# Neighbourhood attention on Trainium2: from units of one head to units of two heads by 512 queries

## The edit

A unit is now both heads by up to 512 queries, and a step has 7 units (two of context, five of local keys). For each key block the score products of head 0 and head 1 are issued one behind the other, from partitions 0 to 63 and 64 to 127, into two neighbouring banks. One addition puts the bias on both heads, one exponential takes both. The values products of a unit come two units later instead of one, head 0 before the fill piece and head 1 behind it. The output accumulators rotate over banks 4, 5 and 6, and all fill products (after the first five) use bank 7, so each waits for the eviction of the one before. The order of the evictions, reciprocals and divisions on ScalarE and VectorE is changed to fit. The part left out at the end counts semaphores of the loads anew.

```diff
@@ -91,35 +91,37 @@
 def att_units(i):
 
     r = 8 * i
-    ctx = [('ctx', 0, r, 8, 0), ('ctx', 1, r, 8, 512)]
+    ctx = [[('ctx', 0, r, 8, 0)], [('ctx', 1, r, 8, 0)]]
     if i == 0:
-        return [ctx,
-                [('E', 1, 0, 8, 0), ('F', 2, 0, 8, 512)],
-                [('F', 3, 0, 8, 0), ('E', 0, 0, 6, 512), ('E', 5, 7, 1, 896)],
-                [('E', 4, 5, 3, 0)]]
+        return ctx + [[('E', 1, 0, 8, 0)],
+                      [('F', 2, 0, 8, 0)],
+                      [('F', 3, 0, 8, 0)],
+                      [('E', 0, 0, 6, 0), ('E', 5, 7, 1, 384)],
+                      [('E', 4, 5, 3, 0)]]
     if i == 3:
-        return [ctx,
-                [('F', 12, 24, 8, 0), ('F', 13, 24, 8, 512)],
-                [('E', 14, 25, 7, 0), ('E', 15, 27, 5, 512), ('E', 10, 24, 2, 832)],
-                [('E', 11, 24, 4, 0)]]
-    return [ctx,
-            [('E', 4 * i + 1, r, 8, 0), ('E', 4 * i + 2, r + 1, 7, 512), ('E', 4 * i + 5, r + 7, 1, 960)],
-            [('E', 4 * i, r, 6, 0), ('E', 4 * i - 2, r, 2, 384), ('E', 4 * i + 3, r + 3, 5, 512),
-             ('E', 4 * i + 4, r + 5, 3, 832)],
-            [('E', 4 * i - 1, r, 4, 0)]]
+        return ctx + [[('F', 12, 24, 8, 0)],
+                      [('F', 13, 24, 8, 0)],
+                      [('E', 14, 25, 7, 0)],
+                      [('E', 15, 27, 5, 0), ('E', 10, 24, 2, 320)],
+                      [('E', 11, 24, 4, 0)]]
+    return ctx + [[('E', 4 * i + 1, r, 8, 0)],
+                  [('E', 4 * i + 2, r + 1, 7, 0), ('E', 4 * i + 5, r + 7, 1, 448)],
+                  [('E', 4 * i, r, 6, 0), ('E', 4 * i - 2, r, 2, 384)],
+                  [('E', 4 * i + 3, r + 3, 5, 0), ('E', 4 * i + 4, r + 5, 3, 320)],
+                  [('E', 4 * i - 1, r, 4, 0)]]
 
 
 UNITS = [att_units(i) for i in range(4)]
 NSTEP = 32
+NU = 7
+NB = 5
 DEN = 2.0 ** -20
 FB_E, FB_F = 576, 512
 FB_N = 4 * FB_E + 8 * FB_F
 
 
 def unit_width(unit):
-    if unit[0][0] == 'ctx' or len(unit) > 1:
-        return unit[-1][4] + unit[-1][3] * 64
-    return unit[0][3] * 64
+    return unit[-1][4] + unit[-1][3] * 64
 
 
 def weight_tiles():
...
@@ -437,12 +439,15 @@
         kst = [w3[:, 512 * i:512 * i + 512] for i in range(2)]
         vst = [w3[:, 1024 + 512 * i:1536 + 512 * i].rearrange("p (t f) -> p t f", t=4) for i in range(2)]
 
-        def bias_of(c, hh, item):
+        def bias_of(c, item):
             kind, j, r, n, off = item
             if kind == 'E':
                 e = r - (2 * j - 3)
-                return Eb[c % 2][:, hh, j % 2, e * 64:(e + n) * 64]
-            return Fb[j // 12][:, hh, j % 2, 0:n * 64]
+                return Eb[c % 2][:, :, j % 2, e * 64:(e + n) * 64]
+            return Fb[j // 12][:, :, j % 2, 0:n * 64]
+
+        def pv_bank(a):
+            return 4 + a % 3
 
         def tensor_program(pe):
             w = Waits(pe)
@@ -713,7 +718,7 @@
                     for k in range(NCH):
                         mm = pe.matmul(ps[:, bank, tt * 128:(tt + 1) * 128], h[:, k, tok:tok + 128],
                                        wv[:, k, 256:384], start=(k == 0), stop=(k == NCH - 1))
-                    if tt < 3:
+                    if tt == 1:
                         yield
                 mm.then_inc(s_vmm, 1)
 
@@ -723,53 +728,56 @@
                     if s == 0:
                         w.wait_ge(s_rstd, 20)
                     else:
-                        w.wait_ge(s_kev, s + 2)
-                    yield from q_product(s + 1, 6 + (5 + 3 * s) % 2)
-                yield
-                if s + 2 < NSTEP:
-                    w.wait_ge(s_vev, s + 2)
-                    yield from k_product(s + 2, 6 + (6 + 3 * s) % 2)
+                        w.wait_ge(s_vev, s + 2)
+                    yield from q_product(s + 1, 7)
                 yield
                 if s + 2 < NSTEP:
                     w.wait_ge(s_qev, s + 2)
-                    yield from v_product(s + 2, 6 + (7 + 3 * s) % 2)
+                    yield from k_product(s + 2, 7)
                 yield
+                if s + 2 < NSTEP:
+                    w.wait_ge(s_kev, s + 3)
+                    yield from v_product(s + 2, 7)
+                yield
 
             def scores(gu):
 
-                s, u = gu // 8, gu % 8
-                c, i, hh, ui = s // 4, s % 4, u // 4, u % 4
+                s, u = gu // NU, gu % NU
+                c, i = s // 4, s % 4
                 b = 2 * (gu % 2)
-                p0 = 64 * hh
                 if gu >= 2:
                     w.wait_ge(s_exp, gu - 1)
                 else:
                     w.wait_ge(s_kev, gu + 1)
                     w.wait_ge(s_vev if gu == 0 else s_qev, 1)
                 w.wait_ge(s_qev, s + 1)
-                for kind, j, r, n, off in UNITS[i][ui]:
+                for kind, j, r, n, off in UNITS[i][u]:
                     if kind == 'ctx':
                         w.wait_ge(s_ctx[c % 2], 48 * (c // 2 + 1))
-                        kl = ctxK[c % 2][p0:p0 + 64, j * 128:(j + 1) * 128]
+                        kl = ctxK[c % 2]
                     else:
                         w.wait_ge(s_kt, 4 * c + j // 4 + 1)
-                        kl = KT[p0:p0 + 64, j * 128:(j + 1) * 128]
+                        kl = KT
                     q0 = (r - 8 * i) * 64
-                    mm = pe.matmul(ps[:, b + off // 512, off % 512:off % 512 + n * 64], kl,
-                                   QT[s % 2][p0:p0 + 64, q0:q0 + n * 64], start=True, stop=True)
+                    for hh in range(2):
+                        p0 = 64 * hh
+                        mm = pe.matmul(ps[:, b + hh, off:off + n * 64], kl[p0:p0 + 64, j * 128:(j + 1) * 128],
+                                       QT[s % 2][p0:p0 + 64, q0:q0 + n * 64], start=True, stop=True)
                 mm.then_inc(s_S, 1)
 
-            def values(gu):
-
-                s, u = gu // 8, gu % 8
-                c, i, hh, ui = s // 4, s % 4, u // 4, u % 4
+            def values(gu, hh):
+
+                s, u = gu // NU, gu % NU
+                c, i = s // 4, s % 4
+                a = 2 * s + hh
                 w.wait_ge(s_exp, gu + 1)
-                if ui == 0 and s:
-                    w.wait_ge(s_on, 2 * (s - 1) + hh + 1)
-                elif ui == 0:
+                if u == 0 and a >= 3:
+                    w.wait_ge(s_on, a - 2)
+                elif u == 0:
                     w.wait_ge(s_vev, 2)
                     w.wait_ge(s_ninit, 3)
-                for m, (kind, j, r, n, off) in enumerate(UNITS[i][ui]):
+                    w.wait_ge(s_rstd, 20)
+                for m, (kind, j, r, n, off) in enumerate(UNITS[i][u]):
                     if kind == 'ctx':
                         w.wait_ge(s_ctx[c % 2], 48 * (c // 2 + 1))
                         vl = ctxV[c % 2][:, j, 64 * hh:64 * hh + 128]
@@ -777,9 +785,11 @@
                         w.wait_ge(s_va, 4 * c + j // 4 + 1)
                         vl = Vx[:, j, 64 * hh:64 * hh + 128]
                     q0 = (r - 8 * i) * 64
-                    mm = pe.matmul(ps[:, 4 + hh, q0:q0 + n * 64], vl, PT[gu % 3][:, off:off + n * 64],
-                                   start=(ui == 0 and m == 0), stop=(ui == 3), skip_group_check=True)
-                mm.then_inc(s_pv, 1)
+                    mm = pe.matmul(ps[:, pv_bank(a), q0:q0 + n * 64], vl,
+                                   PT[gu % 3][:, 512 * hh + off:512 * hh + off + n * 64],
+                                   start=(u == 0), stop=(u == NU - 1), skip_group_check=True)
+                if hh == 1:
+                    mm.then_inc(s_pv, 1)
 
             def attention(l):
                 w.wait_ge(s_relu, n_f1(l - 1, NG - 1, NTB - 1, G - 1))
@@ -799,12 +809,17 @@
                     pass
                 for s in range(NSTEP):
                     fill = fill_step(s)
-                    for u in range(8):
-                        scores(8 * s + u)
+                    for u in range(NU):
+                        gu = NU * s + u
+                        scores(gu)
+                        if gu >= 2:
+                            values(gu - 2, 0)
                         next(fill, None)
-                        if 8 * s + u:
-                            values(8 * s + u - 1)
-                values(8 * NSTEP - 1)
+                        if gu >= 2:
+                            values(gu - 2, 1)
+                for gu in range(NU * NSTEP - 2, NU * NSTEP):
+                    values(gu, 0)
+                    values(gu, 1)
                 w.wait_ge(s_on, 2 * NSTEP)
                 for tb in range(NTB):
                     for oc in range(NCH):
@@ -1117,7 +1132,7 @@
                 if i >= 2:
                     w.wait_ge(s_kt, i - 1)
                     w.wait_ge(s_stk[i % 2], 16 * (i // 2))
-                bank = (0, 3)[i] if i < 2 else 6 + (6 + 3 * (i - 2)) % 2
+                bank = (0, 3)[i] if i < 2 else 7
                 act.activation(out=kst[i % 2], in_=ps[:, bank, :], func=AF.Copy).then_inc(s_kev, 1)
 
```

(81 more changed lines are left out.)

## The computation

```python
    s_loc = jnp.einsum('bqhd,brqchd->bhqrc', q_r, k_win).astype(F32) * ATT_SCALE + bias[None]
    s_ctx = jnp.einsum('bqhd,bkhd->bhqk', q_r, k_ctx).astype(F32) * ATT_SCALE
    s = jnp.concatenate([s_loc.reshape(bsz, NA_HEADS, GRID_W, n_loc), s_ctx], axis=-1)
    p = jax.nn.softmax(s, axis=-1).astype(v.dtype)
...
    return (jnp.einsum('bhqrc,brqchd->bqhd', p_loc, v_win)
            + jnp.einsum('bhqk,bkhd->bqhd', p_ctx, v_ctx))
```

## Where the time went without the edit

| | |
|---|---|
| time, median of 3 runs | 3582.59 us (3558.86 to 3635.73) |
| the profiled execution's own time | 3563.8 us |
| its span, slowest core | 3562.3 us (cores 3544.1 to 3562.3) |
| PE busy | 3169.2 us (89%) |
| DVE busy | 1929.7 us (54%) |
| ACT busy | 1647.7 us (46%) |
| attention steps on that core | about 1725 to 2185 us |

### Its profile

How to read it: one execution, slowest core, us unless ns; L and a number is a source line. 1 busy time by engine, 2 the same in 40 slices (tenths; PEclk the granted TensorE clock), 3 DMA queues, 4 the chain that set the end, 5 groups by cost and what they waited for, 6 DMA issues and landing times.

```text
span 3562.3 us, 47420 instructions; the slowest of 8 cores (3544.1 to 3562.3 us)
## 1 busy us (share of the span) xinstructions
PE 3169.2 (89%) x16352; PEld 1420.4 (40%) x16352; DVE 1929.7 (54%) x2623; ACT 1647.7 (46%) x2133; POOL 191.3 (5%) x248
## 2 busy tenths in 40 slices
PE   1686899999997989999899998999998886899998
PEld 0232344444444434444333333444443332344443
DVE  1698744444664743444666665544445898544445
ACT  3799641113633632114777775511225997512215
POOL 1010000000000000000011100000000000000000
PEclk8898899999997999999999998999999777999999
DMA  9261546553353344644454542364636213413222
GB/s 191 37 83 24 119 61 82 73 70 48 52 96 65 45 57 66 83 65 57 62 85 77 88 80 42 48 83 60 88 49 113 24 20 66 95 24 48 37 36 95
DMA packets 239945, 239.70 MB, mean 67 GB/s; under 512 B 42848, under 2 KB 195552, under 8 KB 239712
## 3 DMA queue, kind: packets, MB, share of 16 engines
q0 software_dynamic: 171840, 163.07, 35.7%
q1 hardware_dynamic: 67872, 73.59, 8.0%
HBM read 352.88 MB, written 33.69 MB: 109 GB/s over the span
## 4 chain that ended last, share of the span: by engine, by line
PE 73%; ACT 12%; issue 6%; DVE 4%; DMA 3%; SPq 1%; ACTq 0%; DVEq 0%; POOL 0%; POOLq 0%
PE ps L857 24%; PE ps L837 22%; PE ps L758 3%; PE ps L780 3%; PE ps L604 3%; PE ps L523 3%; PE ps L554 2%; PE ps L528 2%; PE ps L686 2%; PE ps L817 1%; DVE scr L1271 1%; ACT scr L1170 1%; PE ps L714 1%; DMA wr<-w_mod 1%; ACT xT L996 1%
## 5 line engine op out<-in xcount | busy, mean ns | idle before, releaser
L837 PE MATMUL ps<-h,wr 128*128 128x512 bf16 x4096 | 899.6, 379 | 39.3 <-ACT scr L1188 38.8
L857 PE MATMUL ps<-scr,wr 128*128 128x512 bf16 x4096 | 907.8, 379 | 0.0
L1188 ACT ACTIVATE scr<-ps 128x512 f32<-128x512 f32 x512 | 304.5, 596 | 1198.8 <-PE ps L837 1193.8
L1581 DVE TENSOR_TENSOR scr<-scr 128x512 bf16<-128x512 f32 x512 | 353.9, 692 | 564.9 <-ACT scr L1188 564.9
L1591 DVE SCALAR_TENSOR_TENSOR xT<-ps,mod,xT 128x512 f32<-128x512 f32 x512 | 384.1, 750 | 457.6 <-PE ps L857 457.5
L837 PEld LDWEIGHTS ps<-h,wr 128*128 128x128 bf16 x4096 | 396.7, 98 | 529.5 <-issue 60.9
L857 PEld LDWEIGHTS ps<-scr,wr 128*128 128x128 bf16 x4096 | 399.2, 98 | 479.2
L922 ACT ACTIVATE scr<-xT 128x512 bf16<-128x512 f32 x288 | 178.8, 624 | 243.5 <-DVE xT L1591 87.7
L1170 ACT ACTIVATE scr<-ps 128x1024 bf16<-128x1024 f32 (+3 forms) x256 | 218.6, 855 | 119.2 <-DVE ps L1549 67.3
L1549 DVE TENSOR_TENSOR ps<-ps,scr 128x128 f32<-128x128 f32 (+1 forms) x448 | 197.4, 493 | 131.9 <-PE ps L758 130.5
L947 ACT ACTIVATE h<-scr,mod 128x512 bf16<-128x512 f32 x256 | 203.8, 811 | 103.4 <-DVE scr L1271 103.2
(11 more groups left out here) (124 smaller groups left out, 2819.8 us busy)
## 6 DMA issues: line engine op xcount, KB each, us to landing
wr<-w_ff POOLq DMA_DIRECT2D x64, 1024.0 KB, 12.2
wr<-w_mod POOLq DMA_DIRECT2D x40, 1024.0 KB, 11.9
xT<-xin SPq DMA_DIRECT2D x48, 256.0 KB, 12.4
scr<-w_mod POOLq DMA_DIRECT2D x8, 1024.0 KB, 16.6
scr<-fbias POOLq DMA_DIRECT2D x16, 512.0 KB, 6.7
k_out<-wr SPq DMA_DIRECT2D x32, 256.0 KB, 3.4
v_out<-wr SPq DMA_DIRECT2D x32, 256.0 KB, 3.5
xd<-xT SPq DMA_DIRECT2D x32, 256.0 KB, 4.6
```

The lines of the kernel that those rows point to most:

```text
L837: mm = pe.matmul(ps[:, (v - 1) % 3, :], w1[:, k, (c % 4) * 128:(c % 4 + 1) * 128], h[:, k, tb * TB:(tb + 1) * TB], start=(k == 0), stop=(k ...
L857: mm = pe.matmul(ps[:, 3 + (v - 1) % 3, :], w2[:, k % 4, oc * 128:(oc + 1) * 128], hid[:, k, tb * TB:(tb + 1) * TB], start=(k == 0), stop= ...
L1188: act.activation(out=rl[(v - 1) % 2], in_=ps[:, (v - 1) % 3, :], func=AF.Relu).then_inc(s_relu, 1)
L1581: dve.tensor_tensor(out=hid[:, c, tb * TB:(tb + 1) * TB], in0=r, in1=r, op=ALU.mult).then_inc(s_hid, 1)
```

## Expected

TensorE's in-order stream was taken to set the attention step: 11.0 + 2.4 + 1.4 = 14.8 us against 14.3, times 32 is 16 us more. It took 3592 us, as times before scatter from 3548 to 3638 us.

## Timing with the edit

The kernel now needs 1.6% more time.

The changed kernel is slower: the ratio to the kernel before is 1.0162, 95% interval 1.0121 to 1.0203, about 58 us of 3560. (The plain median after, 3717.53 us of 4 runs from 3617.10 to 4098.53, holds two runs in which one die ran at a lower clock than the other; every ratio here leaves such runs out, and of the last experiment, whose profiled execution was such a one, only the attention stage is read, as it took the same time within 1.3 us on all eight cores.) The forecast was 3592 us, 9 us above the median of before.

What follows compares the result with a forecast made beforehand.

Steps and rivals of the forecast that it cites:

- TensorE at work: Attention stage: TensorE's busy time a step falls from 13.09 us to 11.0 us.
- wait for the key eviction: Value product waits for the key eviction, behind a delayed bias addition and exponential: estimated 1.4 us more a step.
- waits for exponentials: TensorE's 1.2 us of idle time a step: values two units late should end most of these short waits.
- The new wait: Key product of slot 2 waits for the query eviction behind reciprocals and division: chain about 2.9 us, stall about 2.4.
- The products of two heads at once: Score products in different row halves assumed to run at the same time: 4.2 us a step becomes about 2.1.
- within 2%: Whole kernel time within 2% of the time before: chance 0.87.
- spent on the single bank: Attention stage: the overlap's gain is used up by waits on shared bank 7; sum 16 us more.
- The slow side: Row groups do not overlap, stalls stay whole: 16.9 us a step, 3667 us; slower by over 2% had chance 0.08.
- The fast side: Stalls vanish nearly wholly: 12.2 us a step, 3516 us, hardly 2%; faster by over 2% had chance 0.05.

Runs made afterwards that it cites:

- the last experiment: Changed kernel with both score products of a key block reading partitions 0 to 63, one row group; ratio to the kernel before 1.0254, stage 547.4 us.

## Looking back

### Why the kernel became slower, and where the prediction was right and wrong

The main cause is the place of one instruction in VectorE's list. The query eviction, which frees the one PSUM bank that all query, key and value products now share, stood behind the division of head 0, and so behind both reciprocal activations of that head. TensorE, which works in order, idled about 2.4 us a step ahead of the key product, and behind 21 of 29 such stalls its clock fell to half. With that eviction moved ahead of the division and nothing else changed, the attention stage fell from 513 to 451 us, and the ratio to the kernel before from 1.016 to 1.0009 (0.9996 to 1.0022). Of these 62 us the clock is 18: with the stall kept but filled with repeated products the stage took 495.5 us.

Means over 28 steps in the middle of the stage, core 1, in us; the forecast's terms stand beside them:

| | forecast | changed kernel | its stall filled | query eviction first | kernel before |
|---|---|---|---|---|---|
| TensorE at work | 11.0 | 12.35 | 11.26, and 2.16 of added products | 11.50 | 12.89 |
| wait for the query eviction | 2.4 | 2.40 | 0.25 | 0.23 | 0 |
| wait for the key eviction | 1.4 | 0.69 | 1.22 | 1.01 | 0 |
| waits for exponentials | 0 | 0.69 | 0.52 | 0.75 | 1.15 |
| wait for a division | 0 | 0 | 0 | 0.53 | 0 |
| a step | 14.8 | 16.13 | 15.41 | 14.01 | 14.04 |

**Where the change acts, and what bounds it: right.** The prediction had TensorE's in-order stream, its work and its waits, set the step. Nearly the whole difference lies in the attention stage, 458 us before and 513 us after, while all three engines had less to do.

**The new wait: right in kind and size.** The chain of Ln, Exp, division and query eviction was put at 2.9 us and a stall at 2.4 us; the trace shows 2.84 us from the start of Ln to the key product in one step, and a mean stall of 2.40 us.

**The wait for the key eviction: right in kind.** It was an estimate of 1.4 us. With the clock up it is 1.22 us, in the changed kernel 0.69: there it is 1.2 us in steps without the half clock, and mostly 0 to 1.0 in the others, since slower products in front of it used the time.

**The products of two heads at once: right in kind, too large.** The prediction assumed that the score products' busy time would halve, from 4.2 to 2.1 us a step. It fell to 2.6 us at full clock, and TensorE's work in all by 1.6 us instead of 2.1. Two 512-column products take 0.39 us in different row groups against 0.60 us in one, and the record of a single one is 0.38 us (mean of 210 in the kernel before). So the second adds next to nothing in the other row group, and 0.21 us in the same one; what doesn't halve is the remaining 0.18 us, once for each run of products. Halving the 4.2 us took it for granted that these runs fall from 8 a step to 4, but a step has 7 units. Three more runs of 0.18 us are 0.5 us a step, an estimate that agrees with 2.6 against 2.1. The Trainium skill (TensorEngine Tiling (Array Packing), Key Properties) says that tiles can run matmuls in parallel; the trace agrees. Put in one row group, the same products made the stage 34 us longer still, so the overlap is a real gain within a slower kernel.

**The clock: missing from the sum, and this is the largest step that failed.** The prediction kept TensorE at its full pace and counted a stall at its own length. Behind 21 of 29 stalls on core 1 the granted clock fell to 0.50 for about 3.4 us (four key products 1.91 us instead of 1.02), and this raised TensorE's work from 11.26 to 12.35 us a step. The step grew by less, from 15.41 to 16.13, since 0.5 us of it was taken out of the wait for the key eviction. Two measurements give the price. With the same stall filled by ten repeated products, the key product started no earlier, yet the stage fell from 513.4 to 495.5 us and its clock rose from 0.91 to 0.99: 18 us. And in the changed kernel itself a step with the half clock took 16.4 us and one without it 15.5; 21 times 0.87 us is 18 us too (an estimate, since steps of different blocks differ by up to 0.5 us anyhow). The Trainium skill (TensorE: Matmul & The Clock Gate, Part 1) says that activity releases the throttle and that the two levels are 1.2 and 2.4 GHz; here both levels show.

**The waits for exponentials: put at nothing.** The prediction said that values two units late should end most of them, and its sum has none. They fell from 1.15 to 0.69 us a step (0.52 with the clock up). Here the prediction also contradicts itself: its step of 12.2 us with no new wait is 11.0 plus the old 1.2 us of idle time, and its sum then starts from 11.0. From 12.2 the sum would be 16.0 us, the number measured over the whole stage; that would have been luck, as the clock is not in it and the waits for the key eviction and the exponentials were smaller.

**The sum.** Forecast: 11.0 + 2.4 + 1.4 = 14.8 us a step, 16 us more in all. Measured: 16.0 us a step over the whole stage, 55 us more. By the means of the middle, what the forecast lacked a step is 0.7 us for the clock, 0.5 for the overestimated overlap and 0.5 for the exponentials, less 0.2 that the key eviction was put too high.

**Range and sides.** Its own 16 us on top of the median of 3582.59 us give 3599 us; the prediction took 3592, naming only the scatter of the times before. The measured ratio times that median is 3641 us, just above the range of 3548 to 3638. It is a loss of 1.6%, and its interval reaches 1.0203, so "within 2%" is likely but not settled; "about even" was wrong, as the interval starts at 1.0121. The prediction called the gain "spent on the single bank". It was not the single bank as such: with the eviction moved the bank is still shared by all three products, and the kernel is as fast as before. The slow side it named, row groups that don't overlap, did not happen; brought about in an experiment it gave 17.1 us a step, near the 16.9 named. The fast side, 12.2 us a step, would have needed the waits for division, key eviction and exponentials to shrink too; with only the query eviction moved a step is 14.0 us.

What stays open: why the kernel with the query eviction moved, with 1.4 us less TensorE work a step (11.50 us against 12.89), has a step in the middle of the same length as the kernel before (14.01 and 14.04). The work saved came back as waits: 0.23, 0.53, 1.01 and 0.75 us in the table, against 1.15 before. None of them was removed by itself, so it isn't shown whether the shared bank, the divisions or the longer additions and exponentials on 1024 columns hold the step there.

### What to carry to other kernels

When products of an in-order engine share one buffer, write down for each eviction everything that stands ahead of it in the evicting engine's list: an eviction that is ready to run is late if it is listed behind an operation that waits for a third engine. List the one that frees the shared buffer first; here that was worth 62 us of stage for a one-line move. When a change adds a stall to TensorE, price the pace of the work behind it as well as the stall, by the granted clock of the windows around a like stall. And when products are to overlap, halve only the part of their time that grows with the columns (here 0.21 us of 0.39), and keep the rest for each run of products.

### What the runs showed of the hardware that was not expected

A stall of 2.35 to 2.65 us once a step, with TensorE otherwise busy for most of the 16 us, was enough to bring the granted clock to 0.50 behind 21 of 29 stalls on core 1 and 20 to 23 on the others, for about 3.4 us, beginning 0.1 to 1.4 us after the work had begun again and while TensorE was busy. Stalls of the same length in the same trace, 8 of them on core 1, had no half clock behind them; the runs don't show what decides it. Waits of 1.0 to 1.5 us in the middle of the stage in the kernels with a filled or shortened stall were never followed by it (clock 1.00 over the 28 steps of both, core 1). Issuing ten useless products of 512 columns in the idle time made the stage 18 us shorter. The half clock did not depend on products of two row groups running at once: with both in one row group it came behind 28 of 29 stalls.
